# Mixing two expert rows per token on TensorE with diagonal weights, and the next layer's norm by token tile

## The diff under test

The two weights of each token become two diagonal 128x128 matrices per token tile (`weigh_diag`), made by VectorE after the second expert block. Mixing and turning are one accumulating pair of float32 matmuls for each feature chunk: row chunk times diagonal, over both rows. ScalarE's scaling and VectorE's mixing are gone. In the first layer, all four parts of the modulation sum and the turn of the parameter columns go ahead of the mixing; X is squared, summed and spilled by token tile as each tile is finished; the sums for shift and scale go to one PSUM bank between the third and the last steps; and the copy and sum of the first projection weights' high and low parts are started sooner. In the last layer, warm matmuls of two stand between the tiles.

```diff
+        weigh_diag = sqkv[:, D:2 * D].rearrange("p (r t s) -> p r t s", r=2, t=NT)
+        x_tile = [heads(sc[:, i * D:(i + 1) * D], NC) for i in range(2)]
+        x_spill = x_dram.rearrange("p (c s) -> p c s", c=NC)
...
 # TensorE, new
+            def tile_square_sum(t):
+                if t == 0:
+                    free(2)
+                eng.wait_ge(sq_ready[t % 2], p.next(sq_ready[t % 2]))
+                for c in range(NC):
+                    ins = mm(ps[:, 2, tt(t)], ones[:, :], x_tile[t % 2][:, c], c == 0, c == NC - 1, last=c == NC - 1)
...
+            def next_mods():
+                eng.wait_ge(summed, p.next(summed))
+                for m in range(NC):
+                    mm(ps[:, 3, NCOLP + m:NCOLP + m + 1], acc[1][:, tt(m)], ones[:, 0:1])
+                for half in range(2):
+                    eng.wait_ge(emptied[7 - half], p.so_far(emptied[7 - half]))
+                for m in range(NC):
+                    ins = mm(ps[:, 3, NCOLP + NC + m:NCOLP + NC + m + 1], mod_row[:, tt(m)], ones[0:1, 0:1], last=m == NC - 1)
+                ins.then_inc(mods_filled, p.gives(mods_filled))
...
 # TensorE, start of a layer: the turn of pcols, row_section(0), section(1, 1) only for l == 0;
 # the chunk-wise square sums and warm(3, 5) for l == 1 are gone
...
 # TensorE, after the expert blocks
+                eng.wait_ge(diag_ready, p.next(diag_ready))
                 if l + 1 < DEPTH:
                     for i in ROW_PLACES:
                         p.mark(place_loaded[i], loads(i))
-                    mod_part(0)
-                    mod_part(1)
+                    for n in range(RING):
+                        mod_part(n)
+                    eng.wait_ge(params_loaded, p.next(params_loaded, param_count(l + 1)))
+                    alone()
+                    turn(ps[:, 3, 0:NCOLP], pcols[0:NCOLP, :], k=NCOLP)
+                else:
+                    warm(20, 2)
                 for t in range(NT):
-                    warm(((20, 2, 2, 2), (6, 0, 0, 0))[l + 1 < DEPTH][t], 2)
-                    if l + 1 < DEPTH and t:
-                        mod_part(*((2, (0, 1)), (3, (0,)), (3, (1,)))[t - 1])
-                    eng.wait_ge(mixed[t % 2], p.next(mixed[t % 2]))
+                    if l + 1 == DEPTH and t:
+                        warm(2, 2)
+                    eng.wait_ge(y_loaded[t], p.next(y_loaded[t], 16))
                     if t >= 2:
                         eng.wait_ge(mixed_used, p.next(mixed_used))
-                    for f in range(2):
-                        b = 4 * (t % 2) + f
-                        for k in range(4):
-                            c = 4 * f + k
-                            ins = turn(ps[:, b, tt(k)], y_two[t][:, 1, tt(c)], last=f == 1 and k == 3)
+                    for c in range(NC):
+                        for r in range(2):
+                            ins = mm(ps[:, 4 * (t % 2) + c // 4, tt(c % 4)], y_two[t][:, r, tt(c)], weigh_diag[:, r, t],
+                                     r == 0, r == 1, last=(c, r) == (NC - 1, 1))
                     ins.then_inc(mixed_turned[t % 2], p.gives(mixed_turned[t % 2]))
+                    if l + 1 < DEPTH and t == 2:
+                        tile_square_sum(0)
                 p.mark(mixed_used)
                 p.mark(x_ready)
-                warm(4, 2)
+                if l + 1 < DEPTH:
+                    next_mods()
+                    for t in range(1, NT):
+                        tile_square_sum(t)
+                else:
+                    warm(4, 2)
...
 # ScalarE, start of layer 2
-                    eng.wait_ge(x_ready, p.so_far(x_ready))
-                    eng.dma_start(x_dram, flat(X[:, :, :])).then_inc(x_spilled, p.gives(x_spilled, 16))
                     row_copy()
-                    feature_norm()
-                for u in range(2):
+                    for t in range(NT):
+                        sem, i = x_ready if t == NT - 1 else mixed_used, t % 2
+                        eng.wait_ge(sem, p.next(sem))
+                        eng.wait_ge(sq_used[i], p.so_far(sq_used[i]))
+                        p.mark(sq_used[i])
+                        act(x_tile[i], X[:, :, tt(t)], ACT.Square).then_inc(sq_ready[i], p.gives(sq_ready[i]))
+                        eng.dma_start(x_spill[:, :, tt(t)], X[:, :, tt(t)]).then_inc(x_spilled, p.gives(x_spilled, 16))
+                        if t == NT - 2:
+                            split_high(("hf", 0))
+                    mean_root()
+                for u in range(1 if l else 0, 2):
                     split_high(("hf", u))
...
 # ScalarE, after the expert blocks
-                for t in range(NT):
-                    eng.wait_ge(y_loaded[t], p.next(y_loaded[t], 16))
-                    act(y_two[t][:, 0], y_two[t][:, 0], ACT.Copy, scale=weigh[:, 0, t:t + 1]).then_inc(
-                        first_scaled, p.gives(first_scaled))
...
 # VectorE, start of layer 2
+                    split_low(("hf", 0))
+                    eng.wait_ge(mods_filled, p.next(mods_filled))
+                    v.tensor_copy(colT[:, :], bank(3, NCOLP)).then_inc(vector_step, p.gives(vector_step))
+                    eng.wait_ge(vector_step, p.given(vector_step))
+                    v.tensor_tensor(mod[:, 0:2 * NC], ps[:, 3, NCOLP:NCOLP + 2 * NC], colT[:, 0:2 * NC], ALU.add).then_inc(
+                        vector_step, p.gives(vector_step))
...
 # VectorE, in the expert loop
+                    if j == 1:
+                        eng.wait_ge(h_stored, p.next(h_stored, 16 * NT))
+                        eng.wait_ge(routed, p.given(routed))
+                        for t in range(NT):
+                            for r in range(2):
+                                ins = v.tensor_scalar(weigh_diag[:, r, t], ident[:, :], weigh[:, r, t:t + 1], None, ALU.mult)
+                        ins.then_inc(diag_ready, p.gives(diag_ready))
...
 # VectorE, after the expert blocks
                 for t in range(NT):
-                    eng.wait_ge(first_scaled, p.next(first_scaled))
-                    v.scalar_tensor_tensor(out=y_two[t][:, 1], in0=y_two[t][:, 1], scalar=weigh[:, 1, t:t + 1],
-                                           in1=y_two[t][:, 0], op0=ALU.mult, op1=ALU.add).then_inc(
-                        mixed[t % 2], p.gives(mixed[t % 2]))
-                    if t:
-                        add_mixed(t - 1)
-                add_mixed(NT - 1)
+                    add_mixed(t)
```

More of the change, by code:

```diff
@@ L389, in build @@
         (rows_gathered, rows_used, turned, gate_up_done, hidden_ready, down_done,
-         y_ready, y_stored, mixed, mixed_turned) = (signals(n) for n in (
+         y_ready, y_stored, mixed_turned) = (signals(n) for n in (
              "rows_gathered", "rows_used", "turned", "gate_up_done", "hidden_ready",
-             "down_done", "y_ready", "y_stored", "mixed", "mixed_turned"))
+             "down_done", "y_ready", "y_stored", "mixed_turned"))
         y_loaded, lifted = signals("y_loaded", NT), signals("lifted")
@@ L412, in build @@
          h_copied, h_stored,
-         routed, expert_used, silu_ready, hidden_turned, hidden_copied, first_scaled, mixed_used,
+         routed, expert_used, silu_ready, hidden_turned, hidden_copied, diag_ready, mods_filled, mixed_used,
          scaled, summed, act_high, act_ready) = (signal(n) for n in (
@@ L421, in build @@
              "h_copied", "h_stored", "routed", "expert_used", "silu_ready", "hidden_turned",
-             "hidden_copied", "first_scaled", "mixed_used", "scaled", "summed", "act_high", "act_ready"))
+             "hidden_copied", "diag_ready", "mods_filled", "mixed_used", "scaled", "summed", "act_high", "act_ready"))
         waited = signal("waited")
@@ L700, in _ @@
                         if i == 4:
-                            eng.wait_ge(x_spilled, p.next(x_spilled, 16))
+                            eng.wait_ge(x_spilled, p.next(x_spilled, 64 if l else 16))
                             alone()
@@ L929, in _ @@
             eng.wait_ge(tables_ready, p.next(tables_ready))
+            def tile_square_sum(t):
[4 more added lines that the diff above has]
+                    ins = mm(ps[:, 2, tt(t)], ones[:, :], x_tile[t % 2][:, c], c == 0, c == NC - 1, last=c == NC - 1)
+                if t == NT - 1:
+                    ins.then_inc(filled[2], p.gives(filled[2]))
+                    p.mark(handed[2])
+                    later(sq_used[t % 2])
+                else:
+                    ins.then_inc(sq_used[t % 2], p.gives(sq_used[t % 2]))
+            def next_mods():
[7 more added lines that the diff above has]
+                ins.then_inc(mods_filled, p.gives(mods_filled))
             def square_sum(c):
@@ L1236, in _ @@
             for l in range(DEPTH):
[L1238 to L1249, removed]
+                if l == 0:
+                    free(0)
+                    eng.wait_ge(params_loaded, p.next(params_loaded, param_count(l)))
+                    alone()
```

(31 more changed lines are left out.)

## What the kernel has to compute

```python
for l in range(DEPTH):                      # DEPTH = 2
    mod = c_act @ ada_w[l] + ada_b[l]
    sh1, sc1, gt1, sh2, sc2, gt2 = jnp.split(mod, 6, axis=-1)
    h = modulate(rmsnorm(x, norm_mix[l]), sh1, sc1)
    proj = h @ w_in[l]
    ...                                     # four mixers, merged, x += gt1 * ...
    h2 = modulate(rmsnorm(x, norm_ffn[l]), sh2, sc2)
    x = x + gt2[:, None, :] * moe(h2, router_w, router_bias, moe_w_gate[l], moe_w_up[l], moe_w_down[l])

def moe(h, ...):                            # float32, top 2 of 16 experts in the best of 4 groups
    ...
    hid = jax.nn.silu(jnp.einsum('bsd,edf->bsef', h, w_gate)) * jnp.einsum('bsd,edf->bsef', h, w_up)
    return jnp.einsum('bsef,bse,efd->bsd', hid, combine.astype(h.dtype), w_down)

def rmsnorm(x, gain):
    xf = x * lax.rsqrt(jnp.mean(x * x, axis=-1, keepdims=True) + EPS)
    return xf * gain
```

## Where the time went without the edit

| | before |
|---|---|
| median of 3 runs | 2412.09 us |
| profiled execution | 2409.06 us |
| its span in the trace | 2407.3 us |
| granted TensorE clock, mean | 0.972 of full speed |
| PE busy | 2268.8 us (94%) |
| DVE busy | 1411.2 us (59%) |
| ACT busy | 1005.3 us (42%) |

### One profiled run, no edit

One profiled execution on the slowest core, in us unless ns is written; L12 is line 12 of the kernel. 1 busy time (PEld: TensorE's weight loads), 2 busy tenths in 40 slices (PEclk: granted clock), 3 DMA queues, 4 the chain that ended last, 5 costly groups with the idle time before them and its releaser, 6 DMA issues. The chain is left out here.

```text
span 2407.3 us, 32310 instructions
## 1 busy us (share of the span) xinstructions
PE 2268.8 (94%) x11840; PEld 1703.4 (71%) x11840; DVE 1411.2 (59%) x2657; ACT 1005.3 (42%) x1876; POOL 342.0 (14%) x334
## 2 busy tenths in 40 slices
PE   6999989999899999999899999989988999999997
PEld 3897887786675466777569878877866744677775
DVE  4737765736654635666656477666275455366664
ACT  4423333534453124666335333345344422346662
POOL 2002200000001210444200121000000022024440
PEclk8999999999999999999989999989999999999999
DMA  8221322232216653766643222321322184536652
GB/s 292 88 82 59 96 88 88 66 93 74 75 62 232 211 196 126 290 241 240 234 140 90 88 59 88 123 75 42 95 84 75 58 310 148 227 108 251 245 194 111
DMA packets 192314, 333.67 MB, mean 139 GB/s; under 512 B 30624, under 2 KB 149280, under 8 KB 175904
## 3 DMA queue, kind: packets, MB, share of 16 engines
q1 hardware_dynamic: 169376, 305.33, 37.2%
q0 software_dynamic: 19296, 19.98, 2.6%
q10 hardware_dynamic: 3488, 6.30, 0.7%
HBM read 352.48 MB, written 51.38 MB: 168 GB/s over the span
## 5 line engine op out<-in xcount | busy, mean ns | idle before, releaser
L811 PE MATMUL ps<-H_rounded,WH_rounded 128*128 128x512 f32 x768 | 308.5, 402 | 0.0
L1955 DVE TENSOR_TENSOR ring_rounded<-ring,WH_rounded 128x512 fp32r<-128x512 f32 (+2 forms) x168 | 195.2, 1171 | 186.0 <-ACT WH_rounded L1488 185.8
L811 PE MATMUL ps<-X_rounded,WH_rounded 128*128 128x512 f32 x640 | 288.0, 450 | 13.4 <-ACT CM L1540 6.4
L811 PE MATMUL ps<-WH_rounded,X_rounded 128*128 128x256 f32 (+1 forms) x960 | 281.5, 293 | 17.5 <-issue 16.5
L811 PE MATMUL ps<-ring_rounded,X_rounded 128*128 128x256 f32 (+1 forms) x960 | 278.2, 290 | 0.0
L811 PE MATMUL ps<-WH_rounded,H_rounded 128*128 128x256 f32 (+1 forms) x960 | 277.7, 289 | 0.0
L811 PE MATMUL ps<-X_rounded,ring_rounded 128*128 128x512 f32 x640 | 253.1, 395 | 0.0
L811 PE MATMUL ps<-Y,ring 128*128 128x512 f32 x512 | 221.2, 593 | 1.9 <-ACT Y L1600 1.9
L1488 ACT ACTIVATE WH_rounded<-ring 128x512 fp32r<-128x512 f32 (+2 forms) x168 | 163.6, 985 | 141.2 <-PE ps L811 67.3
L2821 POOL TENSOR_TENSOR M<-M,SC 128x512 f32<-128x512 f32 x48 | 63.2, 1318 | 1092.7 <-DVE SC L2486 1092.7
L811 PEld LDWEIGHTS ps<-WH_rounded,X_rounded 128*128 128x128 f32 x960 | 192.0, 200 | 21.2 <-issue 19.6
(11 more groups left out here) (381 smaller groups left out, 4438.6 us busy)
## 6 DMA issues: line engine op xcount, KB each, us to landing
ring<-in_w_in SPq DMA_DIRECT2D x272, 256.0 KB, 4.0
ring<-in_ada_w SPq DMA_DIRECT2D x80, 256.0 KB, 4.9
Y<-in_moe_w_down SPq DMA_DIRECT2D x18, 1024.0 KB
ring<-in_w_branch SPq DMA_DIRECT2D x64, 256.0 KB, 5.1
ring<-in_moe_w_down SPq DMA_DIRECT2D x14, 1024.0 KB, 6.8
TM<-in_ada_w SPq DMA_DIRECT2D x12, 1024.0 KB, 11.0
DQK<-in_ada_w SPq DMA_DIRECT2D x12, 1024.0 KB, 11.5
gate_logits<-CM SPq DMA_DIRECT2D x44, 256.0 KB, 2.7
```

The source lines that it names most:

```text
L811: ins = nc.tensor.matmul(o, lhsT, rhs, start=start, stop=stop)
L1955: ins = v.tensor_tensor(low[j][:, at:at + size], ring[:, j, at:at + size], high[i][:, at:at + size].bitcast(F32), ALU.subtract)
```

## Forecast, written ahead of the run

The prediction took TensorE to become the limit in the passage between layers and to set the pace in the tail. It summed 5 us gained and some 4.5 us lost to 2410.5 us, range 2404 to 2418 us.

## Timing with the edit

The kernel needs nearly the same time, 0.22% more.

The changed kernel took 2414.65 us (median of 12 runs, 2410.82 to 2420.26) against 2411.05 us of the kernel before (12 runs, 2404.50 to 2413.56). The ratio is 1.0022, with a 95% interval of 1.0012 to 1.0032: slower by some 4 to 5 us (the two medians differ by 3.6 us, the ratio stands for 5.3 us).

The account below looks back on a forecast made before the run.

Parts of the forecast that it names:

- the diagonals' price: Early in each layer's expert loop, VectorE builds eight diagonal matrices with slack; half a microsecond was allowed.
- A 128-column instruction: Mixing on TensorE: estimated at 0.12 us per matmul instruction, so 3.8 us for a tile of 32.
- the 0.17 us: Strongest way to the other side: at this price per mixing instruction, passage gains nothing, tail loses 9 us: 2420 us.
- The passage from layer 1 to layer 2: TensorE becomes the limit; layer 2's first projection matmul starts near 1235 us, not 1240.04 us: about 5 us earlier.
- The square sums of the last three tiles: In the passage from layer 1 to layer 2, on TensorE: three square sums together take 5.8 us.
- The tail after the last block of layer 2: TensorE sets the pace with four mixing tiles, three warm-ups and a last addition, ending near 2402 us: 4 us later.
- 5 gained and 4.5 lost: Whole kernel: the passage gains 5 us; the later tail and the diagonals' allowance are set against it as some 4.5 lost.

## Review

### Why the prediction went wrong

**The failing step: the diagonals' price.** The prediction said that the eight diagonals are built on VectorE early in the expert loop, with slack, and allowed half a microsecond for it. VectorE did have slack: with ten such instructions there, not used, the start of the loop took 51.47 us in layer 1 against 51.07 us without. What had none is the chain that hangs on the indirect weight load which GpSimd issues beside it. With the early build alone added to the kernel before, that kernel went from 2410.82 to 2416.70 us (ratio 1.0029, 1.0018 to 1.0041), and with the build moved to the loop's end the changed kernel took 2410.53 us, the time of the kernel before (1.0001, 0.9992 to 1.0010). So the early build is the cause of the whole measured loss: between the traces of the kernel before and of the changed kernel, the start of the expert loop (first row gather to third scatter) grew by 5.58 us in layer 1 and 1.22 us in layer 2.

**How 1.65 us became 5.6 us.** Shown by the rows: behind the build, GpSimd took 4.80 us and not 1.97 us to issue an indirect load of 1 MB of weights, and the row gather queued behind it went out only afterwards. The weights landed 14.0 us after the start of the issue, against 6.5 us with the build moved; the gathered rows landed 11.0 us after theirs. TensorE waited 3.35 us for them, was busy for 0.66 us out of 4, and the granted clock fell from 1.00 to 0.72 for the next 6 us, so the eight matmul instructions behind the wait took 5.29 us and not 3.60 us. The wait and these slower matmuls are 5.0 of the 5.58 us. Argued only: that the late landing comes from two loads of 1 MB each that SyncE issued at 980.83 and 981.27 us, before the held-up issue ended at 982.64 us (in the kernel before they went out at 979.91 and 980.35 us, after that issue had ended at 978.89 us). No run takes these loads away, but layer 2 speaks for it. There the held-up load had next to nothing of its own to bring (0.00 MB on GpSimd's queue, against 1.05 MB in layer 1), and it still landed 10.9 us after the start of its issue, against 3.1 us with the build moved, while SyncE's queue took 98.5% of the DMA engines' time. The rows behind it landed after 6.2 us and not 11.0 us, TensorE did not wait for them, and layer 2 lost only 1.22 us.

**What held GpSimd up.** Many indirect issues in these traces took 0.97 to 1.02 us, and none took less. Beside the diagonals' place VectorE subtracts rounded weights, four instructions of some 1.16 us. In the kernel before the issue of the weight load ended at 978.89 us, 0.97 us after the third subtraction had started at 977.92 us; in the changed kernel at 982.64 us, 0.98 us after VectorE had left the four subtractions (two operands from SBUF each) for the next product (one from PSUM), at 981.66 us. So in both it seems to wait for a subtraction's end, and behind the early diagonals for the end of all four. The Trainium skill says in "SBUF — State Buffer", section "Who interferes with whom", that a VectorE instruction with two SBUF inputs keeps out a GpSimd instruction that reads SBUF until it ends. By that rule, if the issue counts as reading SBUF, which no run here tests, the load would pass after one subtraction; the trace agrees in the kernel before and in all runs but those with the eight early diagonals, where it was passed over at the ends of three subtractions. Fills of the same length in the diagonals' place left the issue at 1.32 and 1.75 us, and ten diagonals for eight at 1.83 us (one run each). So it missed its turn only with this kind of instruction at this moment, and why stays open.

**What was right.** A 128-column instruction was forecast at 0.12 us, and measured at 0.117 us (3.73 us for the 32 of a tile); the 0.17 us that the prediction named as its main risk did not come. The passage from layer 1 to layer 2 was forecast 5 us shorter, and was 4.75 us shorter in the changed kernel and 3.2 us with the diagonals built late. The square sums of the last three tiles, put at 5.8 us, took 7.25 us in the first and 8.57 us in the second, at a granted clock of 0.79 (1229 to 1237 us) and 0.66 (1223 to 1233 us), each after some 4 us of instructions of one column. The tail after the last block of layer 2 was forecast 4 us longer (4.6 us by its own numbers, 2402 less 2397.4) and was 4.3 us longer, because TensorE set the pace as foreseen: 4.44 us from tile to tile, 3.7 of mixing and 0.7 of warm-up. Gain and loss at the layer ends nearly cancel, as the sum had it; with the build moved the ratio is 1.0001. That the predicted 2410.5 us is so near the 2410.53 us of that kernel is luck in the digits: 5 gained and 4.5 lost would make 2411.6 us of the 2412.09 us before, no step gives the other 1.1 us, and the median of the kernel before was itself 2412.09 us over three runs, 2411.05 us over twelve and 2410.82 us over a later seventeen. The measured 2414.65 us lies within the stated range, but the change made the kernel slower and not a little faster.

**Why it was missed.** The prediction asked whether VectorE had room. It didn't look at the engine beside it in that stretch: GpSimd's queue there holds a scatter, an indirect load and a gather one behind the other, and the gather is needed 10 us later by a TensorE that had no gap there (busy 7.00 us of 7 from 989 us on, in the kernel before).

### What to carry to other kernels

Work put into "idle" time of VectorE beside GpSimd's indirect DMAs is priced by those DMAs: look up how long each indirect issue takes in that stretch (1, 2 or 5 us here), who waits for what it brings, which other loads go out meanwhile, and put the work where GpSimd has only scatters to do. When a change moves several stages, cut both traces at marks that both have; here two stages cancelled and the third, which the change touched in passing, was the result. And moving one-time work by some steps of a loop is a cheap test of where a loss comes from.

### What the runs showed of the hardware that was not expected

- The issue of an indirect weight load took 0.99, 1.32, 1.75, 1.83, 1.97 or 4.80 us, with different work on VectorE beside it; 4.80 us came back to the hundredth in both layers of both kernels with eight early diagonals, though the load moved 1.05 MB in layer 1 and 0.00 MB in layer 2.
- Ten early diagonals held the load up less than eight: an issue of 1.83 us against 4.80 us, and 51.47 us against 55.44 us for the start of the loop in layer 1, each added alone to the kernel before (one trace each).
- TensorE's granted clock fell to 0.66 in a stretch where TensorE was busy throughout (10.00 us of 10, 1223 to 1233 us in the run with the late build), between its two levels of 1.2 and 2.4 GHz, after 4.0 us of instructions that each moved one column.
